# HGRN levels with the keys of both blocks in one stationary

**Profiler page.** How to read it: one execution, slowest core, us unless ns; L and a number is a source line. 1 busy time by engine, 2 the same in 40 slices (tenths; PEclk the granted TensorE clock), 3 DMA queues, 4 the chain that set the end, 5 groups by cost and what they waited for, 6 DMA issues and landing times.

```text
span 989.0 us, 13319 instructions
## 1 busy us (share of the span) xinstructions
PE 977.3 (99%) x5446; PEld 849.7 (86%) x5446; DVE 699.7 (71%) x735; ACT 480.3 (49%) x561; POOL 67.3 (7%) x68
## 2 busy tenths in 40 slices
PE   9999999999999999999999999999999999999997
PEld 8888888888888888999988888888899788888886
DVE  5666657777766676567677776787779878767674
ACT  5667456554533455432235443444369654434342
POOL 0400000000000001008610000000000000000000
PEclk9999999999999999999999999999999999999999
DMA  7664424555555553652224755575244537555531
GB/s 303 224 253 155 146 86 155 207 213 195 189 208 210 179 213 140 241 173 86 86 86 150 260 183 200 177 284 203 75 171 155 205 139 266 185 192 182 196 122 43
DMA packets 27293, 176.37 MB, mean 178 GB/s; under 512 B 3416, under 2 KB 3680, under 8 KB 7648
## 3 DMA queue, kind: packets, MB, share of 16 engines
q1 hardware_dynamic: 27072, 175.44, 50.4%
q10 hardware_dynamic: 160, 0.07, 0.0%
HBM read 174.45 MB, written 1.05 MB: 177 GB/s over the span
## 4 chain that ended last, share of the span: by engine, by line
PE 90%; ACT 4%; DVE 3%; issue 2%; DMA 1%; POOL 0%; POOLq 0%; DVEq 0%; ACTq 0%; SPq 0%
PE ps L1714 20%; PE ps L1687 17%; PE ps L1689 17%; PE ps L1688 17%; PE ps L1717 10%; PE ps L2097 3%; PE ps L1733 2%; ACT wH L557 1%; ACT FF L562 1%; DMA raw<-w_stream 1%; DVE wL L1011 1%; PE ps L1871 1%; PE ps L1767 1%; PE ps L1881 1%; DMA xr<-x_in 0%
## 5 line engine op out<-in xcount | busy, mean ns | idle before, releaser
L1011 DVE TENSOR_TENSOR wL<-raw,wH 128x2048 fp32r<-128x2048 f32 (+2 forms) x155 | 344.9, 2232 | 90.4 <-ACT wH L557 90.2
L557 ACT ACTIVATE wH<-raw 128x2048 fp32r<-128x2048 f32 (+2 forms) x155 | 287.0, 1858 | 114.6 <-PE ps L1717 50.8
L1714 PE MATMUL ps<-aHL,wH 128*128 128x512 f32 x864 | 215.8, 392 | 0.0
L1714 PEld LDWEIGHTS ps<-aHL,wH 128*128 128x128 f32 x864 | 157.2, 189 | 29.4
L1687 PE MATMUL ps<-wL,RR 128*128 128x512 f32 (+1 forms) x384 | 150.8, 393 | 2.3 <-DVE RR L1023 2.3
L1688 PE MATMUL ps<-wH,RR 128*128 128x512 f32 (+1 forms) x384 | 149.7, 390 | 0.0
L1689 PE MATMUL ps<-wH,RR 128*128 128x512 f32 (+1 forms) x384 | 149.6, 390 | 0.0
L1717 PEld LDWEIGHTS ps<-aHL,wL 128*128 128x128 f32 x864 | 117.9, 190 | 8.4
L1717 PE MATMUL ps<-aHL,wL 128*128 128x256 f32 x864 | 120.5, 282 | 0.0
L1687 PE MATMUL ps<-wL,aHL 128*128 128x512 f32 (+2 forms) x296 | 119.1, 402 | 0.2 <-ACT xn L571 0.2
L1689 PE MATMUL ps<-wH,aHL 128*128 128x512 f32 (+2 forms) x296 | 113.9, 385 | 0.0
(11 more groups left out here) (248 smaller groups left out, 1197.5 us busy)
## 6 DMA issues: line engine op xcount, KB each, us to landing
raw<-w_stream SPq DMA_DIRECT2D x152, 1024.0 KB, 4.9
raw<-w_stream SPq DMA_DIRECT2D x6, 512.0 KB, 4.5
FF<-rows_in SPq DMA_DIRECT2D x5, 512.0 KB, 6.0
raw<-w_stream SPq DMA_DIRECT2D x4, 576.0 KB, 5.6
bc<-rows_in SPq DMA_DIRECT2D x4, 512.0 KB, 7.4
xr<-x_in SPq DMA_DIRECT2D x2, 512.0 KB, 4.6
xn<-rows_in SPq DMA_DIRECT2D x1, 1024.0 KB, 4.7
out<-xn SPq DMA_DIRECT2D x4, 256.0 KB, 2.2
```

The lines of the kernel that those rows point to most:

```text
L557: e.activation(weight_slot(i)[0][:, 0:wd], raw[:, slot, 0:wd], ACT.Copy).then_inc(hi, 1)
L1011: e.tensor_tensor(l[:, 0:wd], raw[:, slot, 0:wd], h[:, 0:wd].bitcast(F32), ALU.subtract).then_inc(lo, 1)
L1714: e.matmul(ps[:, b, :], h[:, cs[k]], aHL[:, k].rearrange("p i t -> p (i t)"), start=k == 0, stop=False)
```

**Old kernel.**

| | before |
|---|---|
| median of 3 runs | 990.51 us (990.51 to 990.77) |
| the profiled execution, its own time | 990.78 us |
| the profiled execution, span of its trace | 989.0 us |
| TensorE matmul (PE) busy | 977.3 us, 99% |
| TensorE weight load (PEld) busy | 849.7 us, 86% |
| VectorE (DVE) busy | 699.7 us, 71% |
| ScalarE (ACT) busy | 480.3 us, 49% |
| GpSimd (POOL) busy | 67.3 us, 7% |
| PE's share of the chain that ended last | 90% |

**Task.**

```python
proj = h @ w_in
q, fl, v, g = jnp.split(proj, [HG_KDIM, 2 * HG_KDIM, 2 * HG_KDIM + HG_VDIM], axis=-1)
q = jax.nn.silu(q.astype(jnp.float32))
log_f = jnp.logaddexp(jnp.log(lbv), jnp.log1p(-lbv) + jax.nn.log_sigmoid(fl))
k = (1.0 - lbv) * jax.nn.sigmoid(-fl)
# S_t = diag(f_t) S_{t-1} + k_t v_t^T,  o_t = S_t^T q_t, for each head
o = o * lax.rsqrt(jnp.mean(o * o, axis=-1, keepdims=True) + EPS) * norm_w
o = o.reshape(B, S, HG_VDIM) * jax.nn.silu(g.astype(jnp.float32))
return o @ w_out
```

**Change tried.** At levels 1 to 7 only half of the keys and half of the queries of a block are used. The change packs the used keys of block 0 and the used keys of block 1, block 1 in reversed order, into one stationary of 128 columns (`pack`, on ScalarE, two buffers) and streams the used queries of both blocks, 128 columns, against it. So one product for each head takes the place of two. The rows of scores of block 1 then stand reversed, so V's rows of block 1 are reversed too, by two products with a reversed identity (`turn_v`) and two copies on ScalarE. The masks, repacked and reversed for block 1, are made by GpSimd during the first block's MLP from a second load, in place of a copy on VectorE in the first stage. GpSimd's product at a level waits for the packed copy instead of that level's product, two levels' scores stand in PSUM at once for each group, and some PSUM banks change place. Sizes of the work in `grow` and `gather` stay.

```diff
+        keys = [nc.alloc_sbuf_tensor_at(f"keys{i}", [128, 1024], F32, offset=rr_at + 4096 * i)[:, :].rearrange(
+            "p (h t) -> p h t", h=8) for i in range(2)]
+        PACKED = {(0, 0): 1, (1, 0): 3, (0, 1): 4, (1, 1): 6}
+        PACKED.update({(lev, g): 4 * lev + 2 * g for lev in range(2, 8) for g in range(2)})
+        VR = xn[:, 1, :]
+        swap = nc.alloc_sbuf_tensor_at("swap", [128, 128], F32, offset=rr_at + 4 * 2048)[:, :]
+
+        masks = FF[:, 7168:9216].rearrange("p (b l t) -> p b l t", b=2, l=8)
+
+        def level_mask(lev):
+            return hmask[:, 0:256] if lev == 0 else hmask[:, 128 + 128 * lev:256 + 128 * lev]
...
+            e.dma_start(masks[:, 0].rearrange("p l t -> p (l t)"), const_d[:, 536:1560]).then_inc(mask_in, 16)
+            e.wait_ge(masked, 1)
+            for lev in range(1, 8):
+                e.dma_start(masks[HS[lev]:128, 1, lev, :], const_d[0:128 - HS[lev], 536 + 128 * lev:664 + 128 * lev]
+                            ).then_inc(mask_in, 16)
...
+            e.memset(masks[:, 1].rearrange("p l t -> p (l t)"), 0.0).then_inc(masked, 1)
+            e.wait_ge(mask_in, 128)
+            for lev in range(8):
+                out = level_mask(lev).rearrange("p (b t) -> p b t", b=2)
+                if lev:
+                    for b in range(2):
+                        m = masks[:, b, lev, :].rearrange("p (n w s) -> p n w s", w=2, s=HS[lev])[:, ::1 - 2 * b, 1, :]
+                        e.tensor_copy(out[:, b, :].rearrange("p (n s) -> p n s", s=HS[lev]), m).then_inc(masked, 1)
+                else:
+                    for b in range(2):
+                        e.tensor_copy(out[:, b, :], masks[:, 0, 0, ::1 - 2 * b]).then_inc(masked, 1)
...
-                    e2 = EE[(lev + 1) % 2][g][:, 0:2 * n].rearrange("p (n w) -> p n w", w=2)
-                    k2 = FF[:, 2048 + 1024 * g:3072 + 1024 * g].rearrange(
-                        "p (n w s) -> p n w s", w=2, s=hs)[:, :, 0, :]
-                    e.wait_ge(leveled, 2 * lev + g + 1)
+                    e2 = EE[(lev + 1) % 2][g][:, 0:2 * n].rearrange("p (h n w) -> p h n w", h=4, w=2)
+                    k2 = K[:, 4 * g:4 * g + 4, :].rearrange("p h (n w s) -> p h n w s", w=2, s=hs)[:, :, :, 0, :]
                     if lev == 1:
-                        e.wait_ge(hg_q, g + 1)
+                        e.wait_ge(leveled, g + 1)
                     else:
+                        e.wait_ge(hg_k, 4 * (lev - 2) + 2 * g + 2)
+                    e.wait_ge(packed, PACKED[lev, g])
+                    if hs < 64:
+                        e.tensor_tensor(k2, k2, e2[:, :, :, 1:2].to_broadcast([128, 4, n // 4, hs]), ALU.mult
+                                        ).then_inc(hg_k, 1)
                         e.wait_ge(hg_q, 2 * (lev - 1) + g + 1)
-                        e.wait_ge(hg_k, 4 * (lev - 2) + 2 * g + 2)
-                    e.tensor_tensor(k2, k2, e2[:, :, 1:2].to_broadcast([128, n, hs]), ALU.mult).then_inc(hg_k, 1)
-                    if hs < 64:
-                        e.tensor_tensor(EE[lev % 2][g][:, 0:n], e2[:, :, 0], e2[:, :, 1], ALU.mult).then_inc(hg_k, 1)
+                        e.tensor_tensor(EE[lev % 2][g][:, 0:n].rearrange("p (h n) -> p h n", h=4), e2[:, :, :, 0],
+                                        e2[:, :, :, 1], ALU.mult).then_inc(hg_k, 1)
+                    else:
+                        e.tensor_tensor(k2[:, :, 0, :], k2[:, :, 0, :], e2[:, :, 0, 1:2].to_broadcast([128, 4, hs]),
+                                        ALU.mult).then_inc(hg_k, 1)
...
+            def pack(lev, g):
+
+                hs = HS[lev]
+                hh = slice(4 * g, 4 * g + 4)
+                if lev == 0:
+                    e.wait_ge(hg_in, 12 + 12 * g)
+                    e.activation(keys[0][:, hh, :], K[:, hh, 255:127:-1], ACT.Copy).then_inc(packed, 1)
+                    return
+                if lev == 1:
+                    e.wait_ge(hg_in, 12 + 12 * g)
+                else:
+                    e.wait_ge(hg_k, 4 * (lev - 2) + 2 * g + 1)
+                if lev > 1:
+                    e.wait_ge(leveled, 2 * (lev - 2) + g + 1)
+                for b, k in enumerate((K[:, hh, 0:128], K[:, hh, 255:127:-1])):
+                    e.activation(keys[lev % 2][:, hh, :].rearrange("p h (n w s) -> p h n w s", w=2, s=hs)[:, :, :, b, :],
+                                 k.rearrange("p h (n w s) -> p h n w s", w=2, s=hs)[:, :, :, b, :], ACT.Copy
+                                 ).then_inc(packed, 1)
...
+            def turned_v(c):
+                e.wait_ge(v_out, c + 1)
+                e.activation(VR[:, 512 * c:512 * c + 512], ps[:, 3, :], ACT.Copy).then_inc(v_turned, 1)
+
+            pack(1, 0)
+            pack(0, 1)
+            pack(1, 1)
+            e.activation(swap, ident[:, ::-1], ACT.Copy).then_inc(swapped, 1)
             split(77)
+            pack(2, 0)
+            pack(2, 1)
             v_in(0)
+            pack(3, 0)
+            split(78)
             v_in(1)
+            pack(3, 1)
+            pack(4, 0)
+            pack(4, 1)
             split(79)
+            turned_v(0)
+            pack(5, 0)
             g_in(2, 0)
+            pack(5, 1)
+            pack(6, 0)
+            pack(6, 1)
+            split(80)
+            turned_v(1)
             g_in(2, 1)
-            split(80)
+            pack(7, 0)
+            pack(7, 1)
...
-                d = AC[:, 4 * g:4 * g + 4, :].rearrange("p h (b t) -> p (h b) t", t=128)
-                m = hmask[:, lev, :].unsqueeze(1).to_broadcast([128, 8, 128])
-                src = ps[:, b0:b0 + 2, :].rearrange("p b (c t) -> p (b c) t", t=128)
-                if hs:
-                    d = d.rearrange("p b (n w s) -> p b n w s", w=2, s=hs)[:, :, :, 1, :]
-                    m = m.rearrange("p b (n w s) -> p b n w s", w=2, s=hs)[:, :, :, 1, :]
-                    src = src.rearrange("p b (n w s) -> p b n w s", w=2, s=hs)[:, :, :, 1, :]
+                d = AC[:, 4 * g:4 * g + 4, :]
                 if lev == 0:
+                    m = level_mask(0).unsqueeze(1).to_broadcast([128, 4, 256])
+                    src = ps[:, b0:b0 + 2, :].rearrange("p b (h t) -> p (b h) t", t=256)
+                else:
+                    d = d.rearrange("p h (c w s) -> p h c w s", w=2, s=hs)[:, :, :, 1, :]
+                    m = level_mask(lev).rearrange("p (c s) -> p c s", s=hs).unsqueeze(1).to_broadcast([128, 4, 128 // hs, hs])
+                    src = ps[:, b0 + (lev + 1) % 2, :].rearrange("p (h c s) -> p h c s", h=4, s=hs)
+                if lev == 0:
+                    e.wait_ge(masked, 17)
...
+                    e.wait_ge(packed, PACKED[0, g])
                 else:
                     e.wait_ge(hg_q, 2 * (lev - 1) + g + 1)
-                    if lev > 1:
-                        e.wait_ge(hg_k, 4 * (lev - 2) + 2 * g + 1)
-                    e.wait_ge(gathered, 2 * (lev - 1) + g + 1)
-                for h in range(4):
-                    for blk in range(2):
-                        c = 256 * (h % 2) + 128 * blk
-                        last = e.matmul(ps[:, b0 + h // 2, c:c + 128], K[:, 4 * g + h, TOK[blk]],
-                                        Q[:, 4 * g + h, TOK[blk]], start=True, stop=True)
+                    e.wait_ge(packed, PACKED[lev, g])
+                    if lev != 2:
+                        e.wait_ge(gathered, 2 * max(lev - 2, 0) + g + 1)
+                for h in range(4 * g, 4 * g + 4):
+                    if lev == 0:
+                        for blk in range(2):
+                            c = 256 * (h % 2) + 128 * blk
+                            last = e.matmul(ps[:, b0 + h // 2 % 2, c:c + 128], keys[0][:, h, :] if blk else K[:, h, 0:128],
+                                            Q[:, h, TOK[blk]], start=True, stop=True)
+                    else:
+                        c = 128 * (h % 4)
+                        last = e.matmul(ps[:, b0 + (lev + 1) % 2, c:c + 128], keys[lev % 2][:, h, :],
+                                        Q[:, h, :].rearrange("p (c w s) -> p c w s", w=2, s=HS[lev])[:, :, 1, :],
+                                        start=True, stop=True)
...
+            def turn_v(c):
+
+                e.wait_ge(copied, COPY["hg1", 1])
+                if c == 0:
+                    e.wait_ge(swapped, 1)
+                else:
+                    e.wait_ge(v_turned, 1)
+                e.matmul(ps[:, 3, :], swap, V[:, 1, 512 * c:512 * c + 512], start=True, stop=True).then_inc(v_out, 1)
+
+            TURNS = {6: 0, 10: 1}
             PIECES = {step: f for f, step in enumerate((0, 1, 2, 3, 5, 7, 9, 11, 13, 15))}
             for step in range(16):
                 level(step % 2, step // 2)
                 if step in PIECES:
                     hg_piece(PIECES[step])
+                if step in TURNS:
+                    turn_v(TURNS[step])
...
-                        last = e.matmul(o, AC[:, h, TOK[t]], V[:, t, c], start=not t, stop=True)
```

(40 more changed lines are left out.)

**Outcome.** Run time went down by 0.73%.

The kernel after takes 983.54 us (median of 4 runs, 982.30 to 984.18) against 990.51 us before: ratio 0.9927, 95% interval 0.9910 to 0.9945, or 7.0 us less. The profiled execution took 983.07 us, its span is 981.3 us, 7.7 us under the span before.

The account below looks back on a forecast made before the run. The prediction took TensorE to bound the levels, busy all 56.40 us: 12.5 us removed, 1.8 us added, 10.7 us less, minus 1 to 3 us of waits for VectorE, so about 8.5 us: 982.0 us, range 979.0 to 986.5.

Parts of the forecast that it names:

- Passes saved and added: TensorE, levels 1 to 7: 14 steps save 0.89 us each, 12.5 us; two products reversing V add 1.8 us; 10.7 us less.
- TensorE waits 1 to 3 us for VectorE: Levels: VectorE's 42.26 us nearly fill the shortened 45.7 us, so TensorE waits 1 to 3 us for queries VectorE multiplies.
- GpSimd starts 7 us earlier and so stays ahead, at no price: Levels: GpSimd's 14 products of 1.6 us start some 7 us earlier and should stay ahead.
- ScalarE's 28 copies: Levels: ScalarE gets 28 more copies at about 0.39 us each, 11 us, and has room, some behind splits and gates.
- The copy for level 5 of the second group: ScalarE's order in the levels: this copy ends about when TensorE wants it.
- One chain of level products, ScalarE's copies and GpSimd's products: Rival, levels: each of 14 steps waits 1 us more than it saves, some 992.5 us; slower overall had chance 0.06.
- Masks made where GpSimd idles, at no cost: Earlier stage: the mask work goes to GpSimd, where it idles; no time was charged for it.

**Why the prediction was right, and the step that missed.**

**The main cause.** The time fell by 7.0 us because TensorE, busy without a gap in the levels, has half the passes in 14 of their 16 steps. With each packed product issued twice, and all else as after the change, the kernel took 992.96 us, above the 990.88 us of the kernel before beside it. What the passes are worth is 10.7 us: with GpSimd's level products cut to one element, which leaves out part of the computation, so that nothing made TensorE wait, the stretch from level 0 to the products across blocks took 45.37 us, against 56.09 us before. Of this, 2.7 us came back as waits (48.11 us in the kernel after), which leaves 8.0 us. Between that and the 7.0 us measured stand 0.66 us of a longer wait in an earlier stage (the masks, below) and the spread of the runs.

**Passes saved and added.** The prediction had 12.5 us off and two products to reverse V at 0.89 us each, together 10.7 us less. The trace after has 0.89 us for a step that took 1.78 us, and 0.86 us for such a product. This was right.

**TensorE waits 1 to 3 us for VectorE.** It waits, and loses 2.7 us, each time for the product that multiplies a level's queries, at levels 3 and 4. Size and line were right. The reason was only half of it: the prediction took VectorE's 42.26 us as given, and saw a queue that starts late and nearly fills the shorter stretch. In the trace VectorE's busy time rose to 46.05 us in that shorter stretch. Its products of 1024 elements went from 1.2 to 2.5 us, those of 512 from 0.78 to 1.05 us. With GpSimd's products cut to one element they took 1.21 and 0.69 us, VectorE 38.51 us, and TensorE did not wait. With VectorE's masked copies cut to one head of four, its products stayed slow (1.08 us), VectorE was busy 41.15 us of a stretch of 45.50 us, and TensorE did not wait either. So what sets the pace is VectorE's queue, and GpSimd's products made it too long. The queue that the prediction had in mind, 42.26 us, would by these two runs have made TensorE wait little or not at all (no run has just that length), so it is in part luck that the 2.7 us fell between 1 and 3 us.

**The step that missed: GpSimd starts 7 us earlier and so stays ahead, at no price.** It did start at 438.19 instead of 445.19 us, and no wait of TensorE was for it. But its products now ran into VectorE's, first the two of level 0, each made 1.3 us longer. Before the change it was mostly GpSimd that paid where the two met: at level 1 one product of TensorE released both, VectorE's product started 0.04 us ahead, and GpSimd's products of 512 elements took a mean of 1.61 us, against 1.33 us after. By the traces the new order handed much of the price to VectorE. Starting GpSimd 6 us later again, behind level 1's own product as before the change, took 3.7 us off VectorE's level products and shortened the stretch by only 0.4 us: TensorE's wait for VectorE fell from 1.6 to 0.5 us, and 1.1 us came anew, by way of ScalarE, from GpSimd's products that were now late. The forecast should have charged VectorE for the overlap, in place of taking GpSimd's head start as free.

**ScalarE's 28 copies.** Forecast 0.39 us each and room for them; they took 0.42 us, and ScalarE was busy 23.35 us of 48.11 us. The copy for level 5 of the second group was expected to end about when TensorE wants it; TensorE had no wait there. Right.

**One chain of level products, ScalarE's copies and GpSimd's products.** This was the way to the other side, some 992.5 us. It did not come: with VectorE's copies shortened TensorE had no gap, though GpSimd's products took 1.64 us there, longer than in the kernel after. Its price was also summed wrong: 14 steps that each wait 1 us more than they save would give about 1006 us (990.5, 14 and 1.8 us for reversing V), and 992.5 us is the time when each step's wait just eats up what it saves.

**Masks made where GpSimd idles, at no cost.** This missed by 0.66 us at one place. In the norm ahead of the MLP, VectorE before, then GpSimd and VectorE after:

```profile
199.28 0.49 DVE L1057 TENSOR_SCALAR xn<-xn,st 128x512 f32<-128x512 f32 x1 [0.73 <-POOL st L489]
```

```profile
199.06 0.96 POOL L521 MEMSET FF<- 128x1024 f32 x1
199.22 1.08 DVE L1135 TENSOR_SCALAR xn<-xn,st 128x512 f32<-128x512 f32 x1 [0.73 <-POOL st L506]
```

GpSimd zeroes the mask area just when VectorE multiplies the rows that TensorE waits for. TensorE's wait at that place grew from 0.43 to 1.09 us, and is 1.09 or 1.10 us in the traces of four further kernels, which differ from the kernel after only in the levels. How much of it is left by level 0 the traces do not tell: level 0 starts 0.35 us later than before (434.11 to 434.46), but in those four kernels, with the same code up to there, it starts between 434.02 and 435.70 us. No run moved this memset, so that it alone is the cause is read from the trace, not tested.

**The size.** 8.5 us was forecast and 7.0 us measured. The waits were 2.7 us where about 2.2 us had been taken off, the wait beside the memset is up to 0.66 us more, and the rest is within the runs of the kernel after (982.30 to 984.18 us).

**What to carry to other kernels.**

Cutting passes on a gapless TensorE pays what the trace shows for them (here 0.89 us for eight passes) until the next queue, here VectorE's, fills the shortened stretch; add that engine's time up against the new length and not the old one. Do not take its durations from the old trace when the change lets GpSimd run beside it: VectorE products with two operands in SBUF took up to 2.6 times as long here (1.78 us for 0.69 us), and a wait that the change takes away may be what had let VectorE go first. Before work is moved to an idle engine, look at which instruction of the critical path it will then stand beside.

**What was not expected of the hardware.**

In these traces VectorE and GpSimd take turns rather than share. VectorE's product of 1024 elements with both operands in SBUF took 1.21 us alone and 2.54 us beside GpSimd, GpSimd's of 512 elements took 1.05 us at best and 2.90 us beside VectorE. That one ended at 441.09 us, and VectorE's product, begun at 439.63 us, ended 1.07 us after it. VectorE's masked copies of 512 elements, whose data come from PSUM, kept their mean of 0.88 to 0.89 us with and without GpSimd's products. The Trainium skill, SBUF — State Buffer, section "Who interferes with whom", says that a VectorE instruction with two SBUF inputs contends with a GpSimd instruction that reads SBUF, and that whichever comes first holds the pair of ports for its whole instruction. This case's traces agree, with the numbers just given. That section also lists `tensor_scalar` among the instructions that can enter a mode with two ports and then contend with GpSimd; the 0.49 us that became 1.08 us beside the memset fits this, though no trace here shows the mode.

A masked copy of 512 elements takes 1.3 us at levels 1 and 2, where its runs are 1 and 2 elements long, and 0.7 us from level 3 on. The kernel with GpSimd on one element shows it without GpSimd's products beside it, level 2 and then level 3:

```profile
455.66 1.31 DVE L1544 COPY_PREDICATED FF<-hmask,ps 128x512 f32<-128x512 uint8 x1
...
459.59 0.69 DVE L1544 COPY_PREDICATED FF<-hmask,ps 128x512 f32<-128x512 uint8 x1
```

A GpSimd product of one element still took a mean of 0.46 us, where one of 512 took 1.05 us at best.
